# Merge of a two-branch mixer: 18 instead of 12 retention branches made ahead of it, and the last unit of the second feed-forward net with the last group's norm in two halves

### What is the reference?

```python
D_MODEL = 1024; D_FF = 2816; H_RET = 4; DK_RET = 128; DV_RET = 256; H_M = 4; DH_M = 128; CHUNK = 128
def _mixer(u, p, s0, rope):
    rq, rk, rv, rg, mq, mk, mv, mo, mi, mf, bg = _split_cols(u @ p['w_in'])
    ...   # retention, both directions, head norm, swish gate: r
    ret_branch = r.astype(dt) @ p['w_ret_up']
    ...   # mLSTM, both directions, head norm: hm
    m_branch = _head_norm(hm, p['m_gn']).astype(dt) @ p['w_m_up']
    gates = jax.nn.sigmoid(bg.astype(f32)).reshape(B, L, N_DIR, D_MODEL)
    merged = gates[:, :, 0] * ret_branch.astype(f32) + gates[:, :, 1] * m_branch.astype(f32)
    return merged.astype(dt) @ p['w_out'], fin
def _layer(x, mod, p, s0, rope):
    sh1, sc1, g1, sh2, sc2, g2, sh3, sc3, g3 = jnp.split(mod, 9, axis=-1)
    x = x + 0.5 * g1 * _swiglu(_modulate(_rmsnorm(x, p['norm_ffn1']), sh1, sc1), ...)
    y, fin = _mixer(_modulate(_rmsnorm(x, p['norm_mix']), sh2, sc2), p, s0, rope)
    x = x + g2 * y
    x = x + 0.5 * g3 * _swiglu(_modulate(_rmsnorm(x, p['norm_ffn2']), sh3, sc3), ...)
    return x, fin
...   # y = _rmsnorm(x, norm_final)
```

### Which lines change?

Six more merge units (12 to 17) have their retention gate and branch made early: one more in part a of each of the heads 1 to 3, and seven units in part c in place of four. They are parked in tiles that are free by then, and the ring loads the weights of blocks 4 and 5 split into an early and a merge part. The output projection's reload of the spilled x waits for the merge unit 12, whose parked tile lies in it, instead of 11. At the end, the matmuls of unit (7, 2) run as two chains of 22 with 256 columns each, and its residual, square, sum, norm matmul, Ln, Exp and final products go by halves of 256 tokens. Blocks 0 to 2 of group 2 are scaled by the norm's weight on ScalarE ahead, and multiplied by the reciprocal root on GpSimd; blocks 3 to 7 stay on VectorE. The group's store is four transfers instead of two. All results are still computed.

```diff
--- before.py
+++ after.py
@@ the load order of the weight ring
-                 + [('mqv', 0), ('mqv', 1), ('upA', 0), ('mqv', 2), ('mqv', 3), ('upA', 1), ('upB', 0), ('upB', 1)]
-                 + [('up', dc) for dc in range(4, 8)]
+                 + [('mqv', 0), ('mqv', 1), ('upA', 0), ('mqv', 2), ('mqv', 3), ('upA', 1), ('upA', 2), ('upB', 0), ('upB', 1), ('upB', 2)]
+                 + [('up', dc) for dc in range(6, 8)]
...
@@ early units
-        EARLY = 12
+        EARLY = 18
...
         PROJ = []
         for h in H4:
-            PROJ += [('x', h, 0, 0), ('vo', h, 0), ('x', h, 0, 1), ('vo', h, 1), ('x', h, 0, 2), ('vo', h, 2), ('x', h, 1, 0), ('vo', h, 3),
-                     ('x', h, 1, 1), ('x', h, 1, 2), ('x', h, 0, 3), ('vo', h, 4), ('g', 2 * h), ('x', h, 1, 3), ('vo', h, 5),
-                     ('r', 2 * h), ('g', 2 * h + 1), ('r', 2 * h + 1)]
-        PROJ += [(i, k) for k in range(8, EARLY) for i in 'gr'] + [('mg', k) for k in range(4)]
+            PROJ += [('x', h, 0, 0), ('vo', h, 0), ('x', h, 0, 1), ('vo', h, 1), ('x', h, 0, 2)]
+            PROJ += [('g', 3 * h - 1)] if h > 0 else []
+            PROJ += [('vo', h, 2), ('x', h, 1, 0), ('vo', h, 3)]
+            PROJ += [('r', 3 * h - 1)] if h > 0 else []
+            PROJ += [('x', h, 1, 1), ('x', h, 1, 2), ('x', h, 0, 3), ('vo', h, 4), ('g', 3 * h), ('x', h, 1, 3), ('vo', h, 5),
+                     ('r', 3 * h), ('g', 3 * h + 1), ('r', 3 * h + 1)]
+        PROJ += [(i, k) for k in range(11, EARLY) for i in 'gr'] + [('mg', k) for k in range(4)]
...
+            if k < 13:
+                b = (16, 17, 18, 19, 20, 21, 22, 23, 15, 1, 2, 3, 4)[k]
+                return xT[:, b // 8, b % 8, :]
+
+            return (Wq[:, 0:4, :].rearrange("p a b -> p (a b)"), Wq[:, 4:8, :].rearrange("p a b -> p (a b)"), Mh[:].rearrange("p a b -> p (a b)"),
+                    consts[:, 384:896], consts[:, 896:1408])[k - 13]
...
@@ the TensorE program: the last unit of FFN 2
+                if n == 2 and (dc, g) == (7, 2):
+                    pe_end(e, k)
+                    return
...
+        def pe_end(e, k):
+
+            v = slot(('w2', 2, 7))[:, 0:2816].rearrange("p (f n) -> p f n", f=22)
+            e.wait_ge(*filled(('w2', 2, 7)))
+            e.wait_ge(*x_ready[2].after(YUNITS[k - 2]))
+            for i in range(2):
+                for f in range(22):
+                    ins = e.matmul(out=P[(4 + k % 2, 0)[i]][:, 0:256], lhsT=v[:, f, :], rhs=hT[2][f][:, 1024 + i * 256:1280 + i * 256],
+                                   start=(f == 0), stop=(f == 21))
+                ins.then_inc(*end_y.at(i))
+            e.wait_ge(*ln_ready[3].after(1))
+            for i in range(2):
+                e.wait_ge(*end_add.after(i))
+                e.matmul(out=P[6 + i][:, 0:256], lhsT=ones_ms[:], rhs=acc[3][0][:, HALF[i]], start=True, stop=True).then_inc(*end_ms.at(i))
...
@@ pe_m_a
+                    if h > 0 and (c, w) == (0, 2):
+                        pe_early_g(e, 3 * h - 1)
                     if 3 * c + w < 4:
                         pe_m_vo(e, h, 3 * c + w)
                         pe_ret_rest(e, 3, at) if h == 0 else pe_m_rest(e, h - 1, at)
                         at += 1
+                        if h > 0 and (c, w) == (1, 0):
+                            pe_early_r(e, 3 * h - 1)
...
@@ pe_m_c
-            pe_early_g(e, 8)
+            pe_early_g(e, 11)
             pe_m_rest(e, 3, 0)
-            pe_early_r(e, 8)
+            pe_early_r(e, 11)
             pe_m_rest(e, 3, 1)
-            pe_early_g(e, 9)
+            pe_early_g(e, 12)
             pe_m_rest(e, 3, 2)
-            pe_early_r(e, 9)
+            pe_early_r(e, 12)
             pe_m_rest(e, 3, 3)
-            pe_early_g(e, 10)
+            pe_early_g(e, 13)
             pe_m_rest(e, 3, 4)
-            pe_early_r(e, 10)
+            pe_early_r(e, 13)
             pe_m_rest(e, 3, 5)
-            pe_early_g(e, 11)
+            pe_early_g(e, 14)
             pe_m_rest(e, 3, 6)
-            pe_early_r(e, 11)
+            pe_early_r(e, 14)
+            pe_early_g(e, 15)
             pe_m_rest(e, 3, 7)
+            pe_early_r(e, 15)
+            pe_early_g(e, 16)
+            pe_m_rest(e, 3, 8)
+            pe_early_r(e, 16)
+            pe_early_g(e, 17)
+            pe_m_rest(e, 3, 9)
+            pe_early_r(e, 17)
             pe_merge_mm(e, 0, 'mg', pe_proj(e, 'mg', 0))
-            pe_m_rest(e, 3, 8)
             pe_merge_mm(e, 1, 'mg', pe_proj(e, 'mg', 1))
-            pe_m_rest(e, 3, 9)
+            pe_m_hm(e, 3, 0)
             pe_merge_mm(e, 2, 'mg', pe_proj(e, 'mg', 2))
-            pe_m_hm(e, 3, 0)
             pe_merge_mm(e, 3, 'mg', pe_proj(e, 'mg', 3))
             pe_m_hm(e, 3, 1)
...
@@ VectorE: FFN 2
+                if n == 2 and (dc, g) == (7, 2):
+                    dve_end(e, k)
+                    return
...
-                    if dc < 7:
+                    if n == 2 and g == 2:
+                        for d in {4: (1,), 5: (2, 3), 6: (4, 5)}[dc]:
+                            dve_add(e, 3, 2, d)
+                    elif dc < 7:
                         dve_add(e, n + 1, g, dc - 3)
             for d in range(4, 8):
                 dve_add(e, n + 1, 2, d)
-            if n == 2:
-                for dc in range(8):
-                    dve_tm(e, 3, 2, dc)
+
+        def dve_end(e, k):
+
+            dve_tm(e, 3, 1, 6)
+            dve_tm(e, 3, 1, 7)
+            dve_add(e, 3, 2, 6)
+            for i in range(2):
+                e.wait_ge(*end_y.after(i))
+                e.scalar_tensor_tensor(out=xT[:, 2, 7, HALF[i]], in0=P[(4 + k % 2, 0)[i]][:, 0:256], scalar=modG[:, 2, 7, 1:2],
+                                       in1=xT[:, 2, 7, HALF[i]], op0=ALU.mult, op1=ALU.add).then_inc(*end_x.at(i))
+                e.wait_ge(*end_sq.after(i))
+                e.wait_ge(*add_ready[3].after((2, 6)))
+                e.tensor_tensor(out=acc[3][0][:, HALF[i]], in0=acc[3][0][:, HALF[i]], in1=sq[3][23 % len(sq[3])][:, HALF[i]],
+                                op=ALU.add).then_inc(*end_add.at(i))
+            for i in range(2):
+                e.wait_ge(*end_rstd.after(i))
+                for dc in range(3, 8):
+                    ins = e.scalar_tensor_tensor(out=xT[:, 2, dc, HALF[i]], in0=xT[:, 2, dc, HALF[i]], scalar=sm('gf', dc, dc + 1),
+                                                 in1=rstd[3][0][:, HALF[i]], op0=ALU.mult, op1=ALU.mult)
+                ins.then_inc(*end_tm.at(i))
...
         def dve_m_c(e):
             for at in range(10):
                 dve_m_rest(e, 3, at)
-                if at in (1, 3, 5, 7):
-                    dve_early(e, 8 + at // 2)
+                if at in (1, 3, 5, 6, 7, 8, 9):
+                    dve_early(e, (1, 3, 5, 6, 7, 8, 9).index(at) + 11)
...
@@ ScalarE
+                if n == 2 and (dc, g) == (5, 2):
+                    for d in range(3):
+                        e.activation(out=xT[:, 2, d, :], in_=xT[:, 2, d, :], func=AF.Identity, scale=sm('gf', d, d + 1)).then_inc(*end_gf.at(d))
+
+        def act_end(e):
+            for i in range(2):
+                e.wait_ge(*end_x.after(i))
+                e.wait_ge(*add_ready[3].after((2, 7 - len(sq[3]))))
+                e.activation(out=sq[3][23 % len(sq[3])][:, HALF[i]], in_=xT[:, 2, 7, HALF[i]], func=AF.Square).then_inc(*end_sq.at(i))
+            for i in range(2):
+                e.wait_ge(*end_ms.after(i))
+                e.wait_ge(*tm_ready[3].after((0, 7)))
+                e.activation(out=rstd[3][0][:, HALF[i]], in_=P[6 + i][:, 0:256], func=AF.Ln, bias=cv[:, 0:1], scale=1.0).then_inc(*end_ln.at(i))
+                e.wait_ge(*end_ln.after(i))
+                e.activation(out=rstd[3][0][:, HALF[i]], in_=rstd[3][0][:, HALF[i]], func=AF.Exp, scale=-0.5).then_inc(*end_rstd.at(i))
...
@@ GpSimd, after its last weight load
+            e.wait_ge(*end_gf.end())
+            for i in range(2):
+                e.wait_ge(*end_rstd.after(i))
+                e.tensor_tensor(out=xT[:, 2, 0:3, HALF[i]], in0=xT[:, 2, 0:3, HALF[i]],
+                                in1=rstd[3][0][:, HALF[i]].unsqueeze(1).to_broadcast([128, 3, 256]), op=ALU.mult).then_inc(*end_pool.at(i))
...
@@ SyncE
-            e.wait_ge(*mg_ready.after((EARLY - 1, 'sum')))
+            e.wait_ge(*mg_ready.after((12, 'sum')))
             for g in G3:
                 e.dma_start(out=xT[:, g], in_=xs_d[:, g]).then_inc(*d_xr[g].at('x'))
-            for g in G3:
+            for g in range(2):
                 for half in range(2):
                     e.wait_ge(*tm_ready[3].after((g, 4 * half + 3)))
                     e.dma_start(out=y_d[:, g, 4 * half:4 * half + 4], in_=xT[:, g, 4 * half:4 * half + 4]).then_inc(*y_out.at((g, half)))
+            for i in range(2):
+                e.wait_ge(*end_pool.after(i))
+                e.dma_start(out=y_d[:, 2, 0:3, HALF[i]], in_=xT[:, 2, 0:3, HALF[i]]).then_inc(*y_out.at((2, i, 0)))
+                e.wait_ge(*end_tm.after(i))
```

(88 more changed lines are left out.)

1 line of the change is left out of this document (removed).

### What does the profiler show before the change?

The page is one execution under the profiler, slowest core; times in us unless marked ns, Lnnn a source line. Parts: engine busy times, 40 slices in busy tenths (PEclk is TensorE's granted clock), DMA queues, the critical chain, the costliest instruction groups (busy, mean ns, idle before and its releaser), DMA issues.

```text
span 1385.0 us, 21339 instructions; the slowest of 8 cores (1376.0 to 1385.0 us)
## 1 busy us (share of the span) xinstructions
PE 1250.7 (90%) x7097; PEld 633.2 (46%) x7097; DVE 586.3 (42%) x1297; ACT 522.4 (38%) x1045; POOL 94.7 (7%) x129
## 2 busy tenths in 40 slices
PE   1688999999998899998798878899999999999994
PEld 0233444444445566664554544344444444444442
DVE  2333112112255766775657565533762211111155
ACT  2454111111156576776555655322462111110022
POOL 1000000000000032222000010000000000000000
PEclk9999999999999999998686989999999999999997
DMA  9915995567237203430210210283130523112212
GB/s 179 213 59 73 165 156 85 87 89 118 42 83 199 47 24 70 85 62 20 43 32 13 50 36 9 54 239 62 31 61 1 99 53 62 35 30 51 54 61 122
DMA packets 20603, 105.65 MB, mean 76 GB/s; under 512 B 2066, under 2 KB 8466, under 8 KB 11922
## 3 DMA queue, kind: packets, MB, share of 16 engines
q0 software_dynamic: 11664, 77.63, 33.4%
q1 hardware_dynamic: 8834, 26.66, 5.4%
HBM read 161.98 MB, written 15.74 MB: 128 GB/s over the span
## 4 chain that ended last, share of the span: by engine, by line
PE 76%; DVE 8%; ACT 6%; issue 5%; DMA 3%; DVEq 0%; POOL 0%; ACTq 0%; another core or an unknown queue 0%; POOLq 0%
PE P L551 16%; PE P L577 16%; PE P L557 16%; PE P L1019 7%; PE P L607 4%; DMA sb_adas<-w_ada 3%; PE P L817 3%; PE P L825 2%; PE P L594 2%; PE P L1044 2%; DVE sb_acc L1110 1%; PE P L835 1%; PE P L851 1%; ACT sb_uT L1764 1%; PE P L528 1%
## 5 line engine op out<-in xcount | busy, mean ns | idle before, releaser
L551 PE MATMUL P<-sb_uT,sb_ring 128*128 128x512 bf16 x1056 | 254.3, 384 | 16.3 <-ACT sb_uT L1764 15.4
L557 PE MATMUL P<-sb_uT,sb_ring 128*128 128x512 bf16 x1056 | 250.7, 380 | 0.0
L1151 DVE TENSOR_TENSOR sb_hT<-sb_sa,P 128x512 bf16<-128x512 f32 x132 | 90.8, 688 | 361.4 <-PE P L557 342.0
L577 PE MATMUL P<-sb_hT,sb_ring 128*128 128x512 bf16 x1056 | 229.4, 379 | 0.0
L1792 ACT ACTIVATE sb_sa<-P 128x512 f32<-128x512 f32 x132 | 78.7, 597 | 335.9 <-PE P L551 335.8
L551 PEld LDWEIGHTS P<-sb_uT,sb_ring 128*128 128x128 bf16 x1056 | 103.2, 99 | 143.0 <-issue 24.5
L557 PEld LDWEIGHTS P<-sb_uT,sb_ring 128*128 128x128 bf16 x1056 | 103.8, 98 | 126.4 <-issue 3.2
L577 PEld LDWEIGHTS P<-sb_hT,sb_ring 128*128 128x128 bf16 x1056 | 103.0, 98 | 125.0 <-issue 2.3
L1746 ACT ACTIVATE sb_sq<-sb_xT 128x512 f32<-128x512 f32 x96 | 57.6, 625 | 166.7 <-DVE sb_xT L1158 71.2
L1158 DVE SCALAR_TENSOR_TENSOR sb_xT<-P,sb_modG,sb_xT 128x512 f32<-128x512 f32 x48 | 36.0, 751 | 138.3 <-PE P L577 138.3
L607 PE MATMUL P<-sb_ring,sb_uT 128*128 128x512 bf16 x384 | 91.9, 386 | 0.0
(11 more groups left out here) (241 smaller groups left out, 1417.5 us busy)
## 6 DMA issues: line engine op xcount, KB each, us to landing
sb_ring<-w_ffn POOLq DMA_DIRECT2D x22, 1024.0 KB, 9.9
sb_adal<-w_ada POOLq DMA_DIRECT2D x14, 1024.0 KB, 13.9
sb_ring<-w_ffn POOLq DMA_DIRECT2D x16, 704.0 KB, 6.7
x_spill<-sb_xT SPq DMA_DIRECT2D x3, 2048.0 KB, 8.3
sb_xT<-x_spill SPq DMA_DIRECT2D x3, 2048.0 KB, 21.0
y<-sb_xT SPq DMA_DIRECT2D x6, 1024.0 KB, 3.9
sb_adas<-w_ada POOLq DMA_DIRECT2D x4, 1024.0 KB, 26.0
sb_xT<-x POOLq DMA_DIRECT2D x2, 2048.0 KB, 59.8
```

Source lines behind the costliest of these rows:

```text
L551: ins = e.matmul(out=P[pi][:], lhsT=v[:, kc, 0, q * 128:(q + 1) * 128], rhs=uT[:, kc, g_slice(g)], start=(kc == 0), stop=(kc == 7))
L557: ins = e.matmul(out=P[pi + 1][:], lhsT=v[:, kc, 1, q * 128:(q + 1) * 128], rhs=uT[:, kc, g_slice(g)], start=(kc == 0), stop=(kc == 7))
L577: ins = e.matmul(out=P[4 + k % 2][:], lhsT=v[:, f, :], rhs=hT[n][f][:, g_slice(g)], start=(f == 0), stop=(f == 21))
L1151: e.tensor_tensor(out=hT[n][2 * i + q][:, g_slice(g)], in0=sa[n][k % 2][:], in1=P[2 * (k % 2) + 1][:], op=ALU.mult).then_inc(*h_ready[n].a ...
```

### How fast was the old version?

| | before |
|---|---|
| median of 3 runs | 1382.67 us (1382.39 to 1383.29) |
| profiled execution, its own time | 1386.61 us |
| its span, slowest core (core 2) | 1385.0 us |
| spans of the 8 cores | 1376.0 to 1385.0 us |
| mean granted TensorE clock, core 2 / core 4 | 0.951 / 0.971 |

### What was expected?

TensorE was taken to bound the merge, and not alone the mLSTM heads ahead of it. From 1382.7 us, about 12 us net for the merge and 9 at the end gave 1361.7 us; 1361.5 expected, between 1353 and 1370.

### Faster or slower?

Run time stayed within half a per cent, down by 0.29%.

| | before | after |
|---|---|---|
| median of 15 timed executions | 1382.39 us | 1379.04 us |
| ratio, 95% interval | | 0.9971 (0.9962 to 0.9980) |
| profiled execution: its own time; span of its slowest core | 1386.61; 1385.0 us | 1376.98; 1375.5 us |
| spans of the 8 cores | 1376.0 to 1385.0 us | 1372.2 to 1375.5 us |

The account below looks back on a forecast made before the run.

Parts of the forecast that it names:

- Removed from the merge: Merge: 96 retention gate and branch matmuls of six units, 0.220 us each, leave it, 21.1 us less.
- One branch more in heads 1 to 3: Heads 1 to 3: three added units fall where TensorE waits, half their time vanishes, 5 us return.
- Three branches more in part c: Last part before the merge: three added units, 10.6 us of work, meet about 6 us idle; 4 to 5 us return.
- its slower case: Heads: moved units stall PSUM banks and lengthen VectorE's chain, clock falls; over 30 us given back, 1388 us; chance 0.02.
- The clock: TensorE: being busier, it may hold a higher granted clock; counted as zero.
- The end: After the last matmul: only the second half's short chain stays, 6 us, plus a 4 us store; about 9 us less.
- a store of 4: Very end of the kernel: the last store, after the second half's chain, takes 4 us.

Follow-up runs that it names:

- the end alone: Only the changed end (halves, GpSimd share), merge as in the kernel before; against that kernel: ratio 0.9984 (0.9965 to 1.0003).
- the merge's part alone: Only the 18 early units in the order of the change, end as in the kernel before; against that kernel: ratio 1.0034 (0.9975 to 1.0093).

### Why was the prediction wrong?

**Main cause.** The kernel gained 4 us and not 21 mainly because the three retention branches added to part c, the end of the mLSTM stage, cost 15.3 us there (40.3 to 55.6 us) where the forecast had 4 to 5. That is more than two thirds of the 22.0 us that the merge saved by all six. The cause is their place in the engines' orders: with the same 18 early branches and the last three moved behind the last mLSTM matmuls, part c took 45.5 us and the median span of the cores fell from 1373.2 to 1361.6 us. The second cause is the end, which gave 2.9 us of the 9 forecast. Part c fell short of the forecast by 10.8 us and the end by 6.1.

**Removed from the merge: right.** The forecast took 96 matmuls of 0.220 us, 21.1 us, out of the merge. It went from 98.0 to 76.0 us, still without a gap. At full clock a matmul takes 0.216 us, so the 96 make 20.7 us; the other 1.3 us is that the merge of before began at half the clock (on core 5 for its first 2.7 us) and the new one did not.

**One branch more in heads 1 to 3: the number right, the reason mostly not.** The forecast let half of 10.4 us of work vanish into TensorE's waits for VectorE and ScalarE, and 5 us return; 4.1 returned. But on core 5, where 4.2 returned, TensorE's idle time fell by only 1.9 us of 38.9. The rest of the added work was made up by the granted clock, whose gain the forecast counted as zero: it was 0.95 in these heads instead of 0.89, and so busy time grew by 6.0 us for 10.4 us of work. The median core tells the same (idle time 2.2 us less, busy time 7.2 us more). That the sum came out is luck.

**Three branches more in part c: the step that failed.** The forecast set 6 us of idle time against 10.6 us of work and let 4 to 5 us return. The 6 us came from a stretch that holds only the last 18 us of part c and the first 4 of the merge; the whole part had 10.2 us of idle time on core 5. But the amount was not what failed. Idle time is filled only by work whose inputs, bank and place in the order are free at that moment. Of the 10.2 us, 5.0 were waits of such products themselves (one was a gate of the merge) for one of the three PSUM banks that they use in turn, and 3.8 us were waits for the last head's norms, which lay behind the mLSTM steps and not between them. The added products were put ahead of those steps on TensorE. ScalarE or VectorE frees their banks in an order of its own, behind mLSTM steps, and these wait for the matmuls held up on TensorE. So each engine waited in turn: the last mLSTM matmuls began 35.7 us into part c instead of 27.6. TensorE's idle time rose from 10.2 to 12.4 us (core 5), and its busy time by 13.1 for 10.4 us of work, since the granted clock fell to its half after the gaps (eight matmuls in 3.57 us, not 1.89). Moving the three units behind the steps took 7.1 us of idle time and 2.4 us of busy time away (medians of the cores), and then part c was only 5.2 us longer than before the change, close to the forecast's 4 to 5. Leaving them out of part c altogether, with three early units fewer, gave a ratio to the kernel before of 0.9931 (0.9888 to 0.9974) against 0.9971 (0.9962 to 0.9980) for the change; the intervals overlap, but the median span was 5.1 us shorter. With two branches a head as before and the seven kept in part c, part c still took 56.7 us, so the fuller heads are not the cause. The forecast did name this way of losing time, as its slower case, and gave it a chance of 0.02; it set in, in one stage of four. (Its price of 1388 us doesn't follow from the "more than 30 us" given back: added to the forecast of 1361.7 they make over 1391.7.)

**The clock.** The forecast counted nothing for it. It gave back 4.4 us in the heads on core 5 (3.2 on the median core). In part c it fell from 0.95 to 0.91 on core 5 and cost 2.7 us there, but the kernel with the same work in a better order had 0.91 and 0.93 in the two and was 8.5 us faster on that core. So the order decides in part c, and the clock is the smaller term.

**The end: right in kind, wrong in size.** Forecast 9 us less, measured 2.9 (19.9 to 17.0). From the last matmul the forecast had 3.1 us to the second half's products, which with the overlap of the first half's ended at 6 us, and a store of 4. The trace of core 2 has 4.3 us to the first product, 7.2 us of products and 5.1 us to the end. Three steps failed. The first half was to run while TensorE made the second; but VectorE still had two products of group 1 and a sum ahead of it and took up the first residual 0.6 us after the last matmul, so both halves ran behind it. GpSimd's share was counted as taken off VectorE; but a VectorE product beside a GpSimd product took 2.12 and 2.02 us where others took 0.47, so GpSimd's two held VectorE for 3.2 us to save it six products of 0.40, 2.4 us. And the last store, one of four smaller ones, was not shorter: 5.1 us, where the forecast had 4. Without GpSimd's share the end took 15.0 us. The Trainium skill, "SBUF — State Buffer", section "SBUF: two separate sides", says that VectorE and GpSimd take a shared pair of ports under an exclusive lock for a whole instruction, and that a VectorE operation with two SBUF inputs takes it against a GpSimd operation that reads SBUF. The trace agrees: VectorE's product has x and the reciprocal root in SBUF, GpSimd's reads the same two tiles, and VectorE's ended 0.28 us after GpSimd's both times.

**What stays open.** Each half of the change was shown by stages, not by times: for the end alone the ratio was 0.9984 (0.9965 to 1.0003) and for the merge's part alone 1.0034 (0.9975 to 1.0093). The better order has two times and no interval. The better order and the end without GpSimd were not tried together. How much of part c's loss is the count of three banks and how much the order alone was not separated; the better order also put the merge's first two gates back between the mLSTM steps, and that was not tried apart from moving the three units. Why the clock was higher in the fuller heads was not tested.

### What carries over to other kernels?

Filler work for an idle engine has to be costed by where in the order it stands. Read which instruction ends each wait and put the filler into that wait, behind the last step that other engines wait for, or it holds up the chain whose waits it was to fill. A wait that is itself one of filler for its bank can't be filled by more of the same. Moving work out of a saturated stage is worth its full price there; look in the stage that receives it for banks and hand-offs that are freed in the order of a third engine. When a forecast comes true, split the stage into idle time, busy time and clock before calling it right. And before a share of VectorE's work goes to GpSimd, check in the trace whether VectorE stands still beside it.

### What did the runs show of the hardware?

That VectorE stops altogether, rather than slows, beside a GpSimd operation on SBUF was not expected: 128x256 f32 products with two SBUF inputs took 0.47 us alone and 2.12 and 2.02 us beside a GpSimd product of 1.80 and 2.06 us. In the eight cores of each of the five profiled kernels with this share (80 pairs) GpSimd's product took 1.79 to 2.09 us, and VectorE's ended 0.28 us after it every time. The f32 product on VectorE with 256 columns took 0.47 us (0.40 from one to the next) against 0.75 for 512 columns, so a half costs more than half. TensorE's granted clock went from 1.00 to 0.50 after a gap of 2.1 us in part c (core 5, at 848.2) and was back at 1.00 at 855.1; eight matmuls took 3.57 us in between and 1.89 after.
